# Computing the projections and convolutions of five output blocks ahead of time, beside blocks that have no output, and keeping them in device memory

## The chip, the cores and the metric

One Trainium2 chip, all 8 of its cores, one launch. The same program runs on every core on other data, with no exchange between cores. The metric is device time in microseconds of the slowest core.

## The reference, cut to what matters

One layer of a mixer network with batch 4, 8192 tokens and width 1024. Each token passes an RMS norm with shift and scale (`adaln`), then one projection to 3592 columns. Of these, three parts of 512 (`gate_b`, `gate_c`, `h_conv`) form a gated convolution; three parts `q`, `k`, `v` of 512 pass a causal convolution of four taps and a SiLU; `z` gates the result; eight columns give decay and step size per head. Then comes a chunked gated delta rule, which carries a state from chunk to chunk:

```python
def step(state, inp):
    attn_c, u_c, w_c, q_c, k_c, gl_c = inp
    v_new = u_c - jnp.einsum('bhck,bhkv->bhcv', w_c, state)
    o_c = jnp.einsum('bhck,bhkv->bhcv', q_c, state) + jnp.einsum('bhcs,bhsv->bhcv', attn_c, v_new)
    state = state * jnp.exp(gl_c)[..., None, None] + jnp.einsum('bhck,bhcv->bhkv', k_c, v_new)
    return state, o_c
...
y = jnp.concatenate([ya, yb], axis=-1) @ w_out[layer]
x = x + gate_m[:, None, :] * y
h = adaln(x, g_norm_ffn[layer], shift_f, scale_f)
gt, up = jnp.split(h @ w_gate_up[layer], 2, axis=-1)
x = x + gate_f[:, None, :] * ((jax.nn.silu(gt) * up) @ w_down[layer])
```

Only `step` needs the state. Everything ahead of it (norm, projections, convolutions, the gated convolution `ya`, SiLU of `z`) depends on the tokens of a block and a few tokens before it.

## The kernel before, in words

Each core takes one half of a sequence of one batch entry: 4096 tokens of its own, in 8 blocks of 512 (blocks 8 to 15), whose output it writes. Ahead of them it runs 8 blocks (0 to 7) over the half before, for their state alone: norm, projections of `k` and `v`, their convolutions, and the delta rule without output. For cores with the first half a mask sets that state to zero. Blocks 0 to 7 are called pre blocks here, 8 to 15 own blocks.

A generator `order()` yields steps such as `("proj", b, t, h)`, and every engine's program walks this one list and issues its part of each step. So the order on each of the five engines, SP's DMA queue among them, is fixed by that list, and each engine works strictly in it; `weave` merges lists evenly. The steps of a block are:

- `norm`, `norm_x`, `norm_T`: square sums on ScalarE (L1617), a root on GpSimd (L1080, L1026), scaling on ScalarE (L1623), 32 transposes on TensorE (L565), evictions to `h1T` on ScalarE (L1636) and VectorE (L1248).
- `proj(b, t, h)`: one group of 8 matmuls of 512 columns (L576), for `k` (t = 1), `v` (2), `q` (0); evictions by ScalarE (L1647) and VectorE (L1260) into `qkvp`. `ab`: 32 small matmuls (L603).
- `z_gate` and `gate_b`: 4 groups each by token (L582); `proj_h`, `proj_c`: 4 groups each (L576); `conv_k`, `conv_v`, `conv_m`: convolutions as matmuls with diagonal weights (L617, L628, L789). Pre blocks have none of these but `conv_k` of `k` and `conv_v`.
- `ksq`, `sumsq`, `k_tok`, `scal0` to `scal3`: squares (L1666), sums and the scalar chain of decays; `rows` (L665), `decay` and, in own blocks, `attn`: matmuls L672 to L697, exponentials on ScalarE (L1709, L1717, L1721), products on VectorE (L1363, L1369, L1372) that give `M`.
- lanes: `M` is stored to device memory (SP, L948), read back by 16 x 16 diagonal blocks (L957), inverted on VectorE (L1387 to L1437), stored (L965) and read back into `T` (L971). These steps are `lane_in`, `lane`, `lane_out`, `lane_T`.
- the body of the chunks: `base`, then `merge_y` and `merge_t` on three levels (L705, L708, L719, L726), then `st_p`, `st_v`, `st_s` (L740, L749, L766), and `st_o` in own blocks; the four chunks follow each other three slots apart. It needs `T`.
- own blocks: `o_T` (8 transposes a chunk, L811, eviction L1777), `out_proj` (L822), the residual (L1559, from `x` loaded again by L942), a second norm, then the feed-forward part: `ffn_g`, `ffn_u` (44 groups of 8, L576) and `ffn_down` (176 matmuls, L851).

Pre block b: `proj_kv(b)` is woven with the lanes of block b - 1 and the end of the body of b - 2 (this is the first part of `A`); then preparation and decays of b with the body of b - 1. Blocks 0 to 5 also carry two jobs each of the conditioning matmuls (`ada`, L555), blocks 2 to 7 the folding of gates into weights (`fold`, VectorE L1235), and blocks 0 to 6 the casting of weights in device memory (`cast`, GpSimd's queue).

Own block b: `proj_kv(b)` with `o_T` of b - 1, `out_proj` and the second norm of b - 1, `z`, convolutions, `h`, `c`, `b`, decays; then the feed-forward part of b - 1, woven with lanes and body of b. Block 8 has this without an output ahead of it, and `proj_kv(9)` is woven into its body. This document calls what lies between the last `ffn_down` of one own block and the first `ffn_g` of the next the section.

Weights stream through a ring of four slots of 1 MB (L884). In the pre blocks slots 0 and 1 hold the weights of `k` and `v`, slots 2 and 3 the conditioning weights.

## Time and profile before

| what | us |
|---|---|
| median of 3 runs | 2705.52 |
| the three runs | 2696.85, 2964.52, 2705.52 |
| span of the profiled execution, slowest core | 2695.0 |
| spans of the 8 cores in it | 2666.7 to 2695.0 |
| TensorE busy in it | 2347.2 (87%) |
| VectorE, ScalarE, GpSimd busy | 1323.5, 981.4, 284.8 |

The profile lists for every engine when it was busy, what ended its idle time, and the clock granted to TensorE (1.0 is 2.4 GHz, 0.5 is 1.2 GHz). TensorE's busy time counts each matmul to its modelled end, so that matmuls in a row are best priced from start to start. All rows are of core 0, the slowest. The execution's time beside its span is not listed apart; the fastest of the three runs lies 1.9 us above the span.

### The profile page before, as it was taken

How to read it: one execution, taken by the hardware profiler on the slowest of the kernel's cores; microseconds unless marked ns; L12 is line 12 of the kernel's file. 1: busy time of each engine (PE TensorE's matmuls, PEld its weight loads, DVE VectorE, ACT ScalarE, POOL GpSimd, SP SyncE). 2: the span in 40 equal slices, each digit the busy share in tenths (PEclk: the TensorE clock that was granted, in tenths of full speed). 3: DMA queues.
4: the chain of work that ended last, by engine and by line, in shares of the span. 5: the costliest groups of instructions: out<-in, count | busy, mean ns of one | idle time of the engine just before them, and what ended most of it. 6: DMA issues, size and time to landing. Idle time of an engine off the chain costs nothing.

```text
span 2695.0 us, 49166 instructions; the slowest of 8 cores (2666.7 to 2695.0 us)
## 1 busy us (share of the span) xinstructions
PE 2347.2 (87%) x15796; PEld 1281.9 (48%) x16040; DVE 1323.5 (49%) x2785; ACT 981.4 (36%) x1661; POOL 284.8 (11%) x573
## 2 busy tenths in 40 slices
PE   4778877767786899999999999999999999999898
PEld 2434544445554454454545445454544545454443
DVE  1236656566567445534634553563455356345512
ACT  1433454434543442352244225224422522441221
POOL 2200011000001110111011010101101010110100
PEclk9888888978797999999999999999999999999999
DMA  8844577555423326444463544446354444625434
GB/s 196 179 113 138 140 185 191 133 131 142 128 84 88 110 83 187 147 137 142 126 189 89 183 138 143 142 126 189 87 176 143 147 142 126 197 80 154 164 115 132
DMA packets 361171, 380.29 MB, mean 141 GB/s; under 512 B 80944, under 2 KB 314672, under 8 KB 360928
## 3 DMA queue, kind: packets, MB, share of 16 engines
q1 hardware_dynamic: 350688, 355.78, 43.1%
q0 software_dynamic: 10240, 21.35, 6.0%
q8 instruction: 142, 2.33, 0.4%
q14 instruction: 101, 0.83, 0.1%
HBM read 364.35 MB, written 52.95 MB: 155 GB/s over the span
## 4 chain that ended last, share of the span: by engine, by line
PE 59%; DMA 12%; DVE 10%; issue 8%; SPq 5%; ACT 4%; POOL 1%; DVEq 1%; ACTq 0%; POOLq 0%
PE ps L576 24%; PE ps L851 9%; PE ps L582 4%; PE ps L822 4%; SPq L971 3%; DMA ring<-wout_bf 3%; PE ps L555 3%; PE ps L617 2%; DMA arena<-w_down 1%; PE ps L708 1%; DMA arena<-b_bc 1%; PE ps L565 1%; DMA ring<-w_ada 1%; DMA arena<-lane_dr 1%; PE ps L628 1%
## 5 line engine op out<-in xcount | busy, mean ns | idle before, releaser
L576 PE MATMUL ps<-arena,ring 128*128 128x512 bf16 x2746 | 625.1, 380 | 5.4 <-DVE arena L1248 1.5
L576 PE MATMUL ps<-h1T,ring 128*128 128x512 bf16 (+1 forms) x1817 | 417.4, 378 | 21.6 <-DVE h1T L1248 10.5
L576 PEld LDWEIGHTS ps<-arena,ring 128*128 128x128 bf16 x2816 | 269.7, 98 | 302.0 <-issue 3.9
L851 PE MATMUL ps<-ring,arena 128*128 128x512 bf16 x1363 | 327.8, 384 | 2.1
L576 PEld LDWEIGHTS ps<-h1T,ring 128*128 128x128 bf16 x1888 | 179.4, 100 | 208.0 <-issue 32.1
L1787 ACT ACTIVATE arena<-ps 128x512 f32<-128x512 f32 x176 | 104.3, 597 | 431.5 <-PE ps L576 431.4
L1565 DVE TENSOR_TENSOR arena<-ps,arena 128x512 bf16<-128x512 f32 x176 | 121.3, 689 | 227.0 <-PE ps L576 212.1
L851 PEld LDWEIGHTS ps<-ring,arena 128*128 128x128 bf16 x1408 | 133.5, 99 | 139.3 <-issue 8.1
L1449 DVE TENSOR_TENSOR arena<-ps,cmb 128x512 bf16<-128x512 f32 x192 | 131.4, 686 | 94.7 <-PE ps L708 93.4
L1026 POOL TENSOR_TENSOR st<-st,prm 128x1 f32<-128x1 f32 (+2 forms) x192 | 163.7, 853 | 28.7 <-POOL st L1080 0.8
L555 PE MATMUL ps<-ring,arena 128*128 128x512 f32 x224 | 106.3, 630 | 39.4 <-DMA ring<-w_ada 39.3
L708 PE MATMUL ps<-arena 128*128 128x128 bf16 x768 | 83.2, 237 | 59.3 <-DMA arena<-lane_dr 44.6
L1647 ACT ACTIVATE arena<-ps 128x512 bf16<-128x512 f32 (+1 forms) x82 | 48.1, 586 | 223.8 <-PE ps L576 223.8
L1260 DVE CAST arena<-ps 128x512 bf16<-128x512 f32 (+1 forms) x82 | 55.4, 676 | 149.5 <-PE ps L576 149.1
L822 PE MATMUL ps<-ring,arena 128*128 128x512 bf16 x496 | 111.7, 379 | 11.8 <-DMA ring<-wout_bf 5.4
L582 PE MATMUL ps<-ring,h1T 128*128 128x512 bf16 x487 | 115.9, 379 | 2.1 <-issue 0.7
L708 PEld LDWEIGHTS ps<-arena 128*128 128x128 bf16 x768 | 63.3, 107 | 105.4 <-issue 80.8
L1080 POOL TENSOR_SCALAR st<-st 128x1 f32<-128x1 f32 x96 | 20.9, 218 | 863.2 <-ACT xsb L1617 862.4
L1738 ACT ACTIVATE arena<-arena 128x512 bf16<-128x512 f32 x64 | 40.3, 629 | 181.1 <-DVE arena L1497 181.1
L617 PE MATMUL ps<-arena,diagq 128*128 128x512 bf16 x367 | 100.1, 398 | 5.1 <-issue 2.1
L726 PE MATMUL ps<-arena 128*128 128x128 bf16 x768 | 80.4, 232 | 18.1 <-DVE arena L1484 10.5
L1617 ACT ACTIVATE xsb<-xin 128x1024 bf16<-128x1024 f32 x64 | 67.2, 1050 | 65.8 <-DMA xin<-x_pre 57.5
(203 smaller groups left out, 3424.5 us busy)
## 6 DMA issues: line engine op xcount, KB each, us to landing
ring<-wgu_bf SPq DMA_DIRECT2D x80, 1024.0 KB, 6.8
ring<-win_bf SPq DMA_DIRECT2D x59, 1024.0 KB, 7.1
ring<-wdn_bf SPq DMA_DIRECT2D x32, 1024.0 KB, 6.7
xin<-x_own SPq DMA_DIRECT2D x48, 512.0 KB, 6.3
ring<-w_ada SPq DMA_DIRECT2D x10, 2048.0 KB, 10.5
xin<-x_pre SPq DMA_DIRECT2D x32, 512.0 KB, 6.2
ring<-wout_bf SPq DMA_DIRECT2D x16, 1024.0 KB, 14.7
out<-arena SPq DMA_DIRECT2D x32, 512.0 KB, 3.4
```

What stands on the lines that cost most here:

```text
L555: mm = pe.matmul(t[:], lhsT=crep[:, kc, :], rhs=src[:, kc, :], start=(kc == 0), stop=(kc == 7))
L576: mm = pe.matmul(t[:, 0:n], lhsT=wt[:, kc, j * P:(j + 1) * P], rhs=hT[:, kc, c0:TB], start=(kc == 0), stop=(kc == 7))
L582: mm = pe.matmul(t[:], lhsT=h1T[:, kc, c * P:(c + 1) * P], rhs=wt[:, kc, :], start=(kc == 0), stop=(kc == 7))
L617: mm = pe.matmul(bank[:], lhsT=diagq[:, cc, tap, :], rhs=qkvp[:, cc, 5 + tap:5 + tap + TB], start=(tap == 0), stop=(tap == 3))
L708: mm = pe.matmul(hs(t, h), lhsT=c4(M[set_of(b)], c)[:, h, :], rhs=c4(T, c)[:, h, :], start=not add, stop=not add or h == 3)
L822: mm = pe.matmul(t[:], lhsT=mixT[:, kc, tt * P:(tt + 1) * P], rhs=rtile(("o", b, hf))[:, kc, :], start=(kc == 0), stop=(kc == 7))
L851: mm = pe.matmul(psk(("fd", b, hf, tt))[:], lhsT=actT[:, J, tt * P:(tt + 1) * P], rhs=rtile(("d", b, hf, G))[:, j, :], start=(J == 0), sto ...
L971: sp.dma_start(out=T[16 * k:16 * k + 16, :, :].rearrange("p a (b c) -> p (a b) c", b=4)[:, :, 16 * k:16 * k + 16], in_=bass.AP(lane_dr.ten ...
L1026: pool.tensor_tensor(out=ap, in0=ap, in1=bass.AP(half.tensor, half.offset, [list(half.ap[0]), [0, n]]), op=ALU.pow).then_inc(*done)
L1449: dve.tensor_tensor(out=c4(W, c), in0=ps3(("y", b, c, lvl)), in1=bch(cmb[:, lvl - 4, :]), op=ALU.mult).then_inc(*W_dve.tick(b, c, lvl))
L1565: dve.tensor_tensor(out=actT[:, J, :], in0=psk(("fu", b, J))[:], in1=sl[:, J % 2, :], op=ALU.mult).then_inc(*fa_dve.tick(b, J))
L1787: act.activation(out=sl[:, J % 2, :], in_=psk(("fg", b, J))[:], func=AF.Silu).then_inc(*fs_act.tick(b, J))
```

## The change

The part of own blocks 8 to 12 that needs no state (norm, `q`, `k`, `v`, `z`, `h`, `c`, `b`, their convolutions and `ya`), called the front here, runs ahead: that of block 8 beside pre block 5, of 9 beside 6, of 10 beside 7, of 11 in block 8's place before the body of 7 ends, of 12 beside the body of 8. Each front writes 20 pieces of 128 x 512 bf16 (four each of `q`, `k`, `v`, `ya`, `z`) into staging tiles (5 tiles for blocks 8 to 10, 8 tiles for 11 and 12) and from there to device memory (`e_store`, 20 DMAs of 128 KB a block). When the block comes up, five DMAs of 512 KB bring it back (`e_load`). The few halo columns that block 8 needs of block 7 are no longer taken from block 7; instead the last 128 tokens of block 7 are loaded, normalised and projected once more for 4 columns (`hx_*` steps), which also removes `q`, `h`, `c` of block 7's last 128 tokens. The fronts' weights use ring slots 2 and 3 alone, since slots 0 and 1 keep those of `k` and `v` until block 12's front. The 12 conditioning jobs after the first four fall on blocks 0 to 4 instead of 0 to 5, the weight casts on blocks 0 to 8 instead of 0 to 6.

```diff
--- before.py
+++ after.py
@@ emit() @@
+    NE = 5
+    NEP = 3
+    E0, E1 = nblk_pre, nblk_pre + NE
+    EL = E1 - 1
+    E_dr = [nc.dram_tensor("e_dr%d" % i, [P, 20 * TB], BF, kind="Internal").ap() for i in range(NE)]
+        stg_tiles = ([stg_a[:, i, :] for i in range(3)] + [vnew[:, i, :] for i in range(2)],
+                     [flat(h2T)[:, i * TB:(i + 1) * TB] for i in range(8)])
-        nad = min(nblk_pre - 1, 6)
-        ncb = nblk_pre - 1
+        nad = nblk_pre - NEP
...
-        cast_of = [list(range(NCAST * b // ncb, NCAST * (b + 1) // ncb)) if b < ncb else [] for b in range(nblk_pre)]
+        cast_of = [list(range(24 * b // nad, 24 * (b + 1) // nad)) if b < nad else
+                   list(range(24 + 24 * (b - nad) // (NEP + 1), 24 + 24 * (b - nad + 1) // (NEP + 1))) for b in range(nblk_pre + 1)]
@@ load() and the plan @@
+            slot = 2 + turns[0] % 2 if early(key[1]) and key[0] in ("pj", "z", "h", "c", "b") else turns[1] % NSLOT
...
-        load(("pj", LP, 0), win_src(G_Q), cast_a, lambda: pj_mm.at(LP, 0, 3))
-        load(("h", LP), win_src(G_H), cast_a, lambda: h_mm.at(LP, 3))
-        load(("c", LP), win_src(G_C), cast_a, lambda: c_mm.at(LP, 3))
+        for b in range(E0, E1):
             load(("pj", b, 0), win_src(G_Q), cast_a, lambda b=b: pj_mm.at(b, 0, 3))
             load(("z", b), win_src(G_Z), cast_a, lambda b=b: z_mm.at(b, 3))
             load(("h", b), win_src(G_H), cast_a, lambda b=b: h_mm.at(b, 3))
             load(("c", b), win_src(G_C), cast_a, lambda b=b: c_mm.at(b, 3))
             load(("b", b), win_src(G_B), cast_a, lambda b=b: gb_mm.at(b, 3))
...
@@ prep_steps(), early_norm(), early_front() @@
+            if early(b):
+                out = [("ab_x", b), ("scal0", b)] + [("ksq", b, t, h) for t in (1, 0) for h in range(4)]
...
+        def early_norm(e):
+            n = norm_steps(e, 0)[0]
+            return ([("hx_load",), ("gap",), ("hx_norm",), ("hx_x",), ("hx_T",)] if e == E0 else []) + n
+
+        def early_front(e):
+
+            def pj(t):
+                return ([("hx_proj", t)] if e == E0 else []) + [("halo_in", e, t)] + [("proj", e, t, h) for h in range(4)] + [("halo_out", e, t)]
+
+            z = [("z_gate", e, c) for c in range(NT)]
+            one = pj(0) + z[:2] + [("conv_k", e, 0, h) for h in range(4)] + pj(1) + z[2:]
+            one += [("conv_k", e, 1, h) for h in range(4)] + pj(2) + [("ab", e)] + [("conv_v", e, c) for c in range(NT)]
+            two = [("hx_proj", 3), ("hx_proj", 4)] if e == E0 else []
+            for j in range(4):
+                two += [("proj_h", e, j), ("proj_c", e, j)]
+            two += [("u_in", e), ("u_halo", e), ("conv_m", e, 0), ("conv_m", e, 1)]
+            for c in range(NT):
+                two += [("gate_b", e, c)] + ([("conv_m", e, c + 1)] if 1 <= c < 3 else []) + ([("gate_y", e, c - 1)] if c else [])
+            return with_stores(one), with_stores(two + [("gate_y", e, 3)])
@@ order() @@
+                if e >= E0:
+                    lanes, body, end = late
+                    one, two = early_front(e)
+                    k = len(body) * len(one) // (len(one) + len(two))
+                    at = prep.index(("sumsq", b))
+                    A = weave(proj_kv(b), extra[:n], casts[:2], lanes, tail, early_norm(e))
+                    A += [("norm_T", e, 0, kp) for kp in range(4)]
+                    A += weave(one, prep[:at], extra[n:], casts[2:4], body[:k])
+                    A += weave(two, prep[at:] + dec, casts[4:], body[k:], [("gap",)] + nxt_n) + nxt_T
...
+            yield from weave(tail + [("e_load", b, 0), ("e_load", b, 2), ("e_load", b, 1)], lanes, early_norm(E0 + NEP), casts[:1])
+            yield from [("norm_T", E0 + NEP, 0, kp) for kp in range(4)]
+            yield from weave(one, body, casts[1:])
+            yield from weave(two, prep + dec, end, [("e_load", b, 3), ("e_load", b, 4)] + early_norm(EL))
+            yield from [("norm_T", EL, 0, kp) for kp in range(4)]
+            lanes, late = chunk_steps(b, 3)
+            one, two = early_front(EL)
+            yield from norm_later(weave(one + two, lanes + late))
...
+                if early(b):
+                    yield from ld[:2] + weave([("e_load", b, 0), ("e_load", b, 2), ("e_load", b, 1)], [("o_T", p, c) for c in range(NT)] + late)
+                    yield from ld[2:] + [("e_load", b, 3), ("e_load", b, 4)]
+                    yield from weave(ops + [n2[7]] + n2T, prep + dec)
@@ sync_program() @@
+            def e_store(e, i):
+                sp.wait_ge(*(yn_dve.at(e, i - 12) if 12 <= i < 16 else z_act.at(e, i - 16) if i >= 16 else
+                             v_act.at(e, i - 8) if i >= 8 else ck_act.at(e, 1 - i // 4, i % 4)))
+                r, k, _ = stg_of(e, i)
+                sp.dma_start(out=E_dr[e - E0][:, i * TB:(i + 1) * TB], in_=stg(e, i)).then_inc(*stg_out[r][k].dma(e, i))
+
+            def e_load(b, i):
...
+                sp.dma_start(out=flat((kT[0], qT, v[0], yn, zs)[i]), in_=E_dr[b - E0][:, i * 4 * TB:(i + 1) * 4 * TB]
+                             ).then_inc(*(kT_in, qT_in, v_in, yn_in, zs_in)[i].dma(b))
```

What it does to the order, at three places. In all rows the names are tiles: `ps` is PSUM, `arena` the SBUF area of most tiles, `ring` the weight slots. Ahead of the change, TensorE in pre block 6, from `ab` (L603) on: `conv_k` (L617) of block 6 is woven with the body of block 5 (L705, L708, L719, L726).

```order
L603 MATMUL ps<-wab,h1T 128x8 x32
L766 MATMUL ps<-arena 128x128 x4
L617 MATMUL ps<-arena,diagq 128x512 x4
L705 MATMUL ps<-identb 128x512
L708 MATMUL ps<-arena 128x128 x4
L617 MATMUL ps<-arena,diagq 128x512 x4
```

After it, the same place (`ab` is L767, the body's first merge L877 and L880, `conv_k` L786, `z_gate` L723):

```order
L767 MATMUL ps<-wab,h1T 128x8 x32
L938 MATMUL ps<-arena 128x128 x4
L708 MATMUL ps<-identb,xsb 128x128 x32
L718 MATMUL ps<-h1T,ring 128x512 x24
L877 MATMUL ps<-identb 128x512
L880 MATMUL ps<-arena 128x128 x4
L718 MATMUL ps<-h1T,ring 128x512 x8
L786 MATMUL ps<-arena,diagq 128x512 x4
L891 MATMUL ps<-arena 128x128 x4
L898 MATMUL ps<-arena 128x128 x4
L723 MATMUL ps<-ring,h1T 128x512 x16
```

The 32 transposes and three of the four `q` groups of block 9 now stand ahead of the first merge of block 5's body, and groups of 8 matmuls stand between the merges.

TensorE in the section ahead of block 9's feed-forward part, from the square sums of block 10 (L643) to the first decay, before: `k_tok` (L651) and the scalar chain (L658, L659, L665) are woven with `proj_h` and `proj_c` of block 10.

```order
L643 MATMUL ps<-onesb,arena 128x1 x32
L651 MATMUL ps<-identb,arena 128x128 x4
L576 MATMUL ps<-h1T,ring 128x512 x16
L658 MATMUL ps<-sc,cst 128x16
L659 MATMUL ps<-sc,cst 128x16
L576 MATMUL ps<-h1T,ring 128x512 x8
L651 MATMUL ps<-identb,arena 128x128 x4
L576 MATMUL ps<-h1T,ring 128x512 x16
```

After, the whole section up to the first decay (`o_T` is L983, `out_proj` L994, square sums L815, `k_tok` L823, chain L830 and L831, `rows` L837, first decay L844):

```order
L983 MATMUL ps<-identb,arena 128x128 x32
L994 MATMUL ps<-ring,arena 128x512 x48
L815 MATMUL ps<-onesb,arena 128x1 x32
L823 MATMUL ps<-identb,arena 128x128 x4
L994 MATMUL ps<-ring,arena 128x512 x16
L830 MATMUL ps<-sc,cst 128x16
L831 MATMUL ps<-sc,cst 128x16
L823 MATMUL ps<-identb,arena 128x128 x12
L837 MATMUL ps<-identb,split 48x128 x3
L844 MATMUL ps<-cmb,identb 128x512
```

The projection groups between these steps are gone; the last output projection stands behind the square sums.

SP's DMA queue in the section ahead of an own block, before (each row with the semaphores that it waits for; L1009 stores the output, L942 loads `x` again):

```order
L1009 DMA out<-arena 128x1024 [waits s_fin_dve]
L942 DMA xin<-x_own 128x1024 [waits s_xs_act] x2
L942 DMA arena<-x_own 128x1024 [waits s_yn_dve,s_ys_dve,s_fin_act] x2
L884 DMA ring<-wout_bf 128x8x512 [waits s_fold1_out,s_fold0_out,s_fd_mm]
L884 DMA ring<-wout_bf 128x8x512 [waits s_fold1_out,s_fold0_out,s_pj_mm]
```

After (L1214 stores the output, L1113 loads `x`, L1177 is `e_load`):

```order
L1214 DMA out<-arena 128x1024 [waits s_fin_dve]
L1113 DMA xin<-x_own 128x1024 [waits s_x1_dve] x2
L1177 DMA arena<-e_dr 128x2048 [waits s_stg10_out,s_stg11_out,s_stg12_out,s_stg13_out,s_p_mm]
L1177 DMA arena<-e_dr 128x2048 [waits s_stg14_out,s_stg15_out,s_stg16_out,s_stg17_out,s_v_mm]
L1177 DMA arena<-e_dr 128x2048 [waits s_stg12_out,s_stg13_out,s_stg14_out,s_stg15_out,s_o_mm]
L1214 DMA out<-arena 128x1024 [waits s_fin_dve]
L1113 DMA arena<-x_own 128x1024 [waits s_fin_act] x2
L1177 DMA arena<-e_dr 128x2048 [waits s_stg10_out,s_stg11_out,s_stg12_out,s_stg13_out,s_ot_mm]
L1177 DMA arena<-e_dr 128x2048 [waits s_stg10_out,s_stg11_out,s_stg16_out,s_stg17_out,s_ot_mm]
L1053 DMA ring<-wgu_bf 128x8x512 [waits s_cast_g,s_fd_mm]
L1119 DMA m_dr<-arena 128x512 [waits s_M_dve,s_m_in] x4
```

Five loads of 512 KB stand between the loads of `x` and the next weights; `k` and `q`, which `ksq` needs, are the first and third of them.

## Rows read from the trace of the kernel before

**Rows 1.** The page, the span in 40 slices (67.4 us each): TensorE busy, its granted clock.

```profile
PE   4778877767786899999999999999999999999898
...
PEclk9888888978797999999999999999999999999999
```

**Rows 2.** Busy time by stretch of the span; columns in the first line.

```profile
core 0: us, PE busy (x) PEld busy (x) DVE busy (x) ACT busy (x) POOL busy (x), PEclk, DMA share, GB/s
484.00:569.00 85.00, 60.23 (x500) 37.93 (x504) 51.91 (x122) 36.55 (x63) 8.48 (x17) 0.84 0.60 142
569.00:647.00 78.00, 56.36 (x483) 35.98 (x483) 49.66 (x119) 36.41 (x63) 7.44 (x14) 0.78 0.44 106
647.00:731.00 84.00, 61.10 (x579) 42.86 (x584) 52.28 (x126) 37.62 (x69) 4.03 (x12) 0.80 0.47 148
731.00:913.00 182.00, 141.93 (x1158) 87.61 (x1174) 119.77 (x282) 69.67 (x120) 17.98 (x32) 0.89 0.31 92
913.00:989.00 76.00, 72.37 (x568) 41.18 (x575) 26.93 (x58) 44.74 (x77) 10.04 (x17) 1.00 0.31 93
1361.00:1460.00 99.00, 94.12 (x690) 51.15 (x700) 35.99 (x70) 47.94 (x83) 14.65 (x24) 1.00 0.53 159
1460.00:1597.00 137.00, 128.44 (x765) 65.57 (x778) 77.66 (x153) 37.43 (x60) 11.20 (x26) 1.00 0.44 135
2535.00:2570.00 35.00, 20.29 (x130) 11.40 (x130) 13.89 (x21) 16.44 (x22) 6.38 (x14) 0.90 0.77 250
```

**Rows 3.** Timeline of TensorE, block 7: start, us, line, tiles, count, idle before.

```profile
658.64 3.62 PE L576 MATMUL ps<-h1T,ring 128*128 128x512 bf16 x16
...
675.08 0.57 PE L705 MATMUL ps<-identb 128*128 128x512 bf16 x1
683.53 0.58 PE L708 MATMUL ps<-arena 128*128 128x128 bf16 x4 [7.88 <-DMA arena<-lane_dr]
```

**Rows 4.** Timeline of the DMA queue (SPq) in block 7.

```profile
646.19 0.32 SPq L948 DMA_DIRECT2D m_dr<-arena  x1
...
672.68 8.38 SPq L971 DMA_DIRECT2D arena<-lane_dr  x8
```

**Rows 5.** Timeline of TensorE in block 6.

```profile
592.53 1.03 PE L603 MATMUL ps<-wab,h1T 128*128 128x8 bf16 x32
...
598.79 0.38 PE L708 MATMUL ps<-arena 128*128 128x128 bf16 x4 [2.87 <-DMA arena<-lane_dr]
```

**Rows 6.** Timeline of the DMA queue (SPq) in block 6.

```profile
567.65 0.32 SPq L948 DMA_DIRECT2D m_dr<-arena  x1
```

**Rows 7.** Timeline of TensorE in the last block, before its feed-forward part.

```profile
2535.29 1.50 PE L811 MATMUL ps<-identb,arena 128*128 128x128 bf16 x24
...
2540.95 6.96 PE L822 MATMUL ps<-ring,arena 128*128 128x512 bf16 x31 [2.41 <-ACT arena L1777]
...
2564.59 3.57 PE L565 MATMUL ps<-identb,xsb 128*128 128x128 bf16 x32 [6.45 <-ACT xsb L1623]
2569.66 1.87 PE L576 MATMUL ps<-arena,ring 128*128 128x512 bf16 x4 [1.50 <-DVE arena L1248]
```

**Rows 8.** Timeline of the DMA queue (SPq) in the same stretch.

```profile
2534.80 0.81 SPq L884 DMA_DIRECT2D ring<-wgu_bf  x1
...
2541.21 1.61 SPq L942 DMA_DIRECT2D xin<-x_own  x2
```

**Rows 9.** Timeline of VectorE in the same stretch.

```profile
2550.24 1.29 DVE L1559 TENSOR_TENSOR arena<-ps,xin 128x512 f32<-128x512 f32 x2 [6.08 <-DMA xin<-x_own]
```

**Rows 10.** Timeline of ScalarE in block 10, scalar chain and decays.

```profile
1421.41 0.30 ACT L1681 ACTIVATE sc<-sc 128x32 f32<-128x32 f32 x1
...
1442.00 0.58 ACT L1709 ACTIVATE arena<-ps 128x512 f32<-128x512 f32 x1
...
1461.06 0.59 ACT L1721 ACTIVATE arena<-ps 128x512 f32<-128x512 f32 x1
```

**Rows 11.** DMA issues: KB each, median us from issue to landing.

```profile
m_dr<-arena SPq DMA_DIRECT2D x64, 128.0 KB, 1.8
```

522 lines of the change are left out of this document (353 added, 169 removed).

## The prediction

> **What bounds the kernel now.** I read the span in slices first. The reader is to see that TensorE is busy 9 tenths from slice 15 on, at full clock, and only 4 to 8 tenths in the slices before, where the clock also dips to 0.7 to 0.9 [rows 1]. The own blocks are bound by TensorE; the pre blocks are not. The table by stretch says how far. In a steady own block the section takes 99 us with TensorE busy 94, and the feed-forward part 137 us with 128 busy, clock 1.00; pre blocks 5, 6 and 7 take 85, 78 and 84 us with TensorE busy 60, 56 and 61, at a clock of 0.78 to 0.84, VectorE and ScalarE under two thirds [rows 2]. So something there waits on a chain. The timeline of block 7 shows one: TensorE issues the first half of `base`'s merge, then stands 7.9 us until the lanes come back from device memory [rows 3]. From the store of the last `M` to the first merge of that body 37.3 us go by [rows 3, 4], and 31.1 us in block 6 [rows 5, 6]. I call this the lane floor and take 34 us. The rest of a pre block, from first merge to the last store of `M`, is the body: 646.2 - 598.8 = 47.4 us in block 6 [rows 4, 5]; the three periods less 34 give 48 on average.
>
> **Prices.** 16 matmuls of 512 columns take 3.62 us with the last one's 0.38 [rows 3]: 0.216 us from start to start. 24 of 128 columns take 1.50 us with the last one's 0.22 left out: 0.056 each [rows 7]. `ab` takes 1.0 us [rows 5]. These are at full clock. A front is then 224 projection matmuls, 48.4 us; 32 convolution matmuls of 512 columns, 6.9; 64 and 48 of 128 columns, 6.3; 32 transposes, 1.8; `ab`, 1.0: 64.4 us. A pre block without it is 64 projection and 16 convolution matmuls of 512 (17.3 us), 64 of 128 for `conv_v` (3.6), `ab` and transposes (2.8), decays, merges and state (about 17): 41 us. That is 41 us of work in 82: by bare work there are 40 us a block to fill, which is the case for the change.
>
> **What is moved, and what it costs early.** Up to block 8's `o_T`, five fronts come in (322 us), and out go block 8's own front (64.4), `k`, `v`, `q` of block 9 with transposes and `ab` (23.5) and the 96 matmuls of 128 columns of block 7 (5.4). The halo steps add some 5 us. Net 234 us of TensorE work. Later 3 x 64.4 and 41 us leave.
>
> *Pre blocks 5 to 7.* The order says where the work goes. The lane floor can hide only what stands ahead of the first merge in TensorE's queue: transposes for b (1.8), `k` and `v` of b (13.8), `ab` (1.0), transposes for the front (1.8): 18.4 us, where 16.6 stood before. Nearly nothing of the front fills this hole, since base's merge stands right behind the third `q` group and TensorE works in order. Also the front's norm must now run inside the floor: two loads of `x` into two buffers, twice, which fits in about 30 us. So 34 us stay. The rest, 41 + 64.4 - 18.4 = 87 us, goes with the body. In a steady feed-forward part TensorE does 125 us of work by these prices in 137 (0.91), with dense work that has no stores, no two-slot weight ring and half as many chain steps to the same work. I take 0.88: 99 us. A period is 34 + 99 = 133, against 82.3 now: +50.7, three times: +152. Ends: 0.91 and a floor of 31 give 126.6 (+133); if nothing of the body's idle time is filled, 48 + 64.4 = 113 and 147 a period (+194). Block 5 has its two conditioning jobs ahead of its `ab`, and they move to blocks that have as much work for their time; no term. The halo steps (a load, a norm, 160 small matmuls) stand in one floor: +10 (5 to 15).
>
> *Block 8's stage.* Now 182 us [rows 2]. After: the floor again, 34, with nothing to hide; then body 7, preparation of 8 and front 11 (27 + 62.6 = 90 us of work, 102 at 0.88); transposes of front 12 alone, 4; then front 12 with lanes and body of 8 (79 us of work, 90). Sum 230: +48. Ends +33 (0.91, floor 31) and +66 (0.82).
>
> *Stores.* 20 stores of 128 KB a front; the same size lands in 1.8 us now [rows 11], five staging tiles against pieces that come every 2 to 4 us. I cost them at nothing; the 0.88 covers a wait. If a store took 7 us, each piece behind it would wait and the stage would lose 2 us a piece.
>
> *Clock.* The granted clock is 1.00 (2.4 GHz) over the steady section and 0.78 to 0.84 over the pre blocks, a mean of both levels [rows 2]. I price the denser bodies at full clock, by the steady rows, and nothing for it elsewhere in this stage; at 0.80 four bodies would take some 90 us more, which is part of rival 2. The Trainium skill ("TensorE: Matmul & The Clock Gate", Part 1) says that the throttled state is the default one and that activity releases it. By that rule the idle end of each floor would also leave the start of each body at 1.2 GHz, some 8 us over four bodies on top of my sum.
>
> **What it gives back.** Sections of blocks 9 to 12. The last block shows a section without a next block: from `o_T` at 2535.3 to the first feed-forward matmul at 2569.7, 34.4 us with TensorE busy 20 [rows 2, 7]. Two waits make it: the residual waits for `x`, issued 5.9 us after `o_T` behind an output store and landed 9 us later [rows 8, 9], and the norm's chain behind the last output projection. In the new sections the same stands, plus: `e_load` of `k`, `v`, `q` behind `x` (1.5 MB; at the 250 GB/s of this stretch [rows 2] they land 17 to 22 us in), then 8 squares, square sums, the last output projection, the scalar chain and four decays. From chain start to last exponential 40 us pass now, the decays alone 20 [rows 10], both stretched by projections between; alone I put the decays at 16 us, behind the norm. 34.4 + 16 = 50 us. Ends: 42 (ScalarE's work alone, 16.4 us [rows 2] plus 8 x 0.63, 16 x 0.6 and the scalars, with little idle) and 56. Block 9: 76 - 50 = 26; blocks 10 to 12: 99 - 50 = 49 each, 147. Transposes and loads of the next norm leave three feed-forward parts: 5. Against this, the third and fourth weight of the feed-forward part are now issued behind the lane loads, and TensorE's idle section may lower the clock at its start: 2 us a block, 8. Gain 170 (146 to 210).
>
> **The sum.** +152 + 10 + 48 - 170 = +40 us on the span of 2695.0. The span is 10.5 us under the median of the runs; I carry the difference over to it: 2705.5 + 40 = 2745 us, 1.5% more. A measurement of this kernel tells about 2% from no change, so this is "same" by a little.
>
> **Rivals.**
> 1. *The dense work fills the body's idle time and shortens the sections fully.* All the better ends: +133 + 5 + 33 - 210 = -39, 2666 us. For it: 40 us of idle time a block and low clock to win back [rows 2]; a steady feed-forward part at 0.91 with a chain woven in. Against: the floors stay, and the sections are a chain of loads, norm and decays. Below 2651 it takes a floor that shrinks as well.
> 2. *Slower: in the pre blocks the front's time adds to the chain's instead of hiding it.* The place is the body of blocks 5 to 7 and of block 8's stage: TensorE works in order, each merge waits for VectorE or ScalarE, whose queues now hold evictions of the front too, and each wait also holds up what stands behind. Price: +194 + 10 + 66 with the sections' worst, -146: +124, 2829 us. It decides from a body of about 105 us (my 99): then the change passes +2%. For it: block 5, the one of the three that also starts with conditioning matmuls, is the longest [rows 2]. Against: the body's chain has four chunks side by side, so a wait of 1 to 2 us finds 1.7 us groups to cover it.
> 3. *Not what it says.* That the weights' two-slot ring holds back every front: slot by slot, only `b`'s load comes late (its slot is free after the last `h` group, three groups ahead), 4 us a front, 20 in all. This is within the 0.88 and gives 2765 if it comes on top.
>
> **Chances and range.** Forecast (2745, own range 2710 to 2780, rival 3 included) 0.47; rival 1 0.23; rival 2 0.30. Below 2651.4 lies some 0.14 of the whole (most of rival 1's lower half); above 2759.6 rival 2 but for 0.04 and 0.12 of the forecast: 0.38; between 0.48. Range 2640 to 2825.
>
> **What would show each step.** Right: bodies of blocks 5 to 7 at 95 to 105 us with a clock near 1.00, periods near 133; a first merge still 31 to 37 us behind the last store of `M`, TensorE idle 10 us and more ahead of it; block 8's `o_T` 200 to 215 us later than 913; sections of blocks 9 to 12 near 50 us, TensorE busy half of them, ending on decays and norm; from block 13 on periods of 236 as now. Wrong: a floor under 25 us, bodies under 92 or over 108, `o_T` of block 8 less than 170 or more than 250 us later, sections of 40 or of 60 us, waits of ScalarE for the staging stores.

## The result and the profile after

The changed kernel takes 2875.6 us (median of 4 runs, 2860.9 to 3054.8), the kernel before 2711.0 beside it: a ratio of 1.062 (95% interval 1.055 to 1.068). It is slower by 6%. One of the four runs (3054.8) and one of the kernel before (2964.5) fell into a state in which some cores are granted a lower clock; all ratios in this document leave such runs out. I had forecast 2745 us, with a range up to 2825. The profiled execution's slowest core is core 2 with a span of 2877.3 us; before it was 2695.0.

This is the page, TensorE's busy share and its granted clock in 40 slices of 71.9 us:

```profile
PE   5888776687979587859989889799999999999888
...
PEclk9778888897989797969979979889999999999999
```

Before, 9 stood in nearly every slice from 15 (944 us) on [rows 1]. Now it takes until slice 27 (1870 us): the stage goes on to slice 17, slice 18 (from 1223 us, a 5) is the section of block 9, and the 8s and 7s with a clock of 0.7 up to slice 26 are the thin sections. This is the table by stretch, core 2: blocks 5, 6 and 7, then the sections of blocks 9, 10 and 13:

```profile
core 2: us, PE busy (x) PEld busy (x) DVE busy (x) ACT busy (x) POOL busy (x), PEclk, DMA share, GB/s
...
513.00:674.00 161.00, 120.11 (x1038) 72.18 (x1050) 66.69 (x150) 66.16 (x112) 20.13 (x43) 0.86 0.49 132
674.00:827.00 153.00, 123.06 (x905) 71.90 (x918) 67.45 (x146) 67.07 (x114) 19.23 (x40) 0.85 0.48 129
827.00:967.00 140.00, 116.73 (x909) 69.03 (x922) 67.84 (x148) 59.24 (x102) 15.57 (x30) 0.91 0.49 129
...
1226.00:1302.00 76.00, 44.17 (x309) 26.09 (x310) 24.14 (x58) 32.87 (x54) 8.95 (x15) 0.64 0.36 116
...
1437.00:1496.00 59.00, 44.89 (x302) 25.85 (x304) 24.52 (x53) 31.61 (x52) 6.29 (x13) 0.68 0.50 165
2021.00:2120.00 99.00, 95.45 (x693) 52.52 (x704) 35.90 (x70) 47.99 (x84) 14.74 (x25) 0.98 0.51 160
```

Blocks 5 to 7 take 161, 153 and 140 us, where they took 85, 78 and 84 [rows 2]. TensorE is busy 117 to 123 of them and not 56 to 61, so it is denser, but 23 to 41 us of each are still idle and the clock is 0.85 to 0.91. A thin section takes 59 us at a clock of 0.68, block 9's 76 with TensorE busy 44. Block 13's section is as before.

What TensorE waited for from the last store of `M` of block 4 to block 8's `o_T` (us in total, times, longest):

```profile
PE ps L708 <- ACT xsb L1892: 32.4, 7, 11.0
PE ps L718 <- DMA ring<-win_bf: 21.5, 4, 8.2
PE ps L912 <- ACT arena L2014: 20.8, 5, 9.4
...
PE ps L961 <- POOL arena L1349: 6.7, 2, 4.0
```

The first row is the front's norm (the transposes wait for `xsb`), the second the weight of `b`, the third a state step, the fourth the halo of `u`. The floor of block 6, TensorE, ScalarE and the DMA queue:

```profile
674.46 3.57 PE L708 MATMUL ps<-identb,xsb 128*128 128x128 bf16 x32 [1.79 <-ACT xsb L1892]
...
699.43 0.38 PE L912 MATMUL ps<-arena 128*128 128x128 bf16 x4 [4.20 <-ACT arena L2014]
...
708.93 3.57 PE L708 MATMUL ps<-identb,xsb 128*128 128x128 bf16 x32 [4.33 <-ACT xsb L1892]
714.25 6.84 PE L718 MATMUL ps<-h1T,ring 128*128 128x512 bf16 x23 [1.74 <-DVE h1T L1474]
720.92 0.38 PE L877 MATMUL ps<-identb 128*128 128x512 bf16 x1
```

```profile
690.77 1.06 ACT L1875 ACTIVATE xsb<-xin 128x1024 bf16<-128x1024 f32 x1 [5.80 <-DMA xin<-x_own]
...
705.04 1.06 ACT L1875 ACTIVATE xsb<-xin 128x1024 bf16<-128x1024 f32 x1 [3.20 <-DMA xin<-x_own]
```

```profile
671.65 2.72 SPq L1119 DMA_DIRECT2D m_dr<-arena  x2
...
679.63 4.30 SPq L1128 DMA_DIRECT2D lane_m<-m_dr  x8
...
684.52 1.96 SPq L1113 DMA_DIRECT2D xin<-x_own  x2
...
703.35 4.66 SPq L1142 DMA_DIRECT2D arena<-lane_dr  x8
```

The last store of `M` ends at 674.4, the first merge comes at 720.9: 46.5 us, where 31 to 37 stood [rows 3 to 6]. The lanes had been requested by 708.0. TensorE waits for `xsb` until 708.9, does 32 transposes at half clock (3.6 us) and three `q` groups, and only then reaches the merge. ScalarE waited 5.8 and 3.2 us for `x`, which was requested behind the lane loads.

In blocks 1 to 4 there are waits that the kernel before did not have, for the weights of the conditioning jobs:

```profile
PE ps L698 <- DMA ring<-w_ada_final: 14.5, 3, 7.9
...
PE ps L698 <- DMA ring<-w_ada: 6.6, 1, 6.6
```

And the section of block 9, the DMA queue, TensorE and VectorE:

```profile
1220.20 14.73 SPq L1159 DMA_DIRECT2D e_dr<-arena  x4
1235.02 0.88 SPq L1113 DMA_DIRECT2D xin<-x_own  x2
...
1240.65 0.46 SPq L1053 DMA_DIRECT2D ring<-wout_bf  x1
```

```profile
1237.11 1.01 PE L983 MATMUL ps<-identb,arena 128*128 128x128 bf16 x8 [8.02 <-DVE arena L1771]
...
1256.74 10.60 PE L994 MATMUL ps<-ring,arena 128*128 128x512 bf16 x40 [14.14 <-DMA ring<-wout_bf]
```

```profile
1233.84 0.69 DVE L1804 TENSOR_TENSOR arena<-arena,st 128x512 bf16<-128x512 f32 x1 [2.02 <-POOL st L1232]
```

The second half of `w_out` is requested 14 us into the section and TensorE waits 14.1 us for it. Ahead of that the section begins before front 12 has ended. VectorE makes the front's last piece of `ya` (L1804) until 1234.5. SP stores it at 1234.6, as the last of the four stores (L1159), and only behind this store stand the loads of `x` and of `w_out`. VectorE comes to the scaling of block 8's last output chunk (L1771) only then, so TensorE waits 8.0 us for the fourth `o_T`. On all 8 cores block 8's `o_T` take 11 to 12 us from first to last, and 3 us in blocks 9 and 10. In block 10 the start of the first and of the last of the decays' eight groups:

```profile
1471.09 0.38 PE L844 MATMUL ps<-cmb,identb 128*128 128x512 bf16 x1 [0.60 <-DVE rowsT L1611]
...
1490.82 0.61 PE L861 MATMUL ps<-cmb,identb 128*128 128x512 bf16 x1
```

They lie 19.7 us apart, each but the first at half clock.

Cores differ by up to 40 us, so I compare kernels by stage with the mean of the 8 cores of each profiled execution, taken from the traces. The column "M(4) to o_T(8)" is from the last store of `M` of block 4 to block 8's first `o_T`; the last column ends with TensorE's last matmul, 9.6 us before the span's end. Fourteen kernels, the changed one among them, have the same blocks 0 to 4 and store `M` of block 4 at 487 to 498 us (mean 491), so differences under some 8 us in the first column, or about 5 in the others, tell nothing.

| kernel | M(4) stored | periods of blocks 5, 6, 7 | block 8's stage | M(4) to o_T(8) | section 9, sections 10 to 12 | o_T(8) to last matmul |
|---|---|---|---|---|---|---|
| before | 478 | 86, 75, 84 | 187 | 432 | 76, 97 | 1762 |
| after | 498 | 163, 149, 143 | 259 | 713 | 73, 57 | 1631 |

The floors (from the last store of `M` to the first merge that uses it) are 54, 46, 46, 36 and 33 us for `M` of blocks 4 to 8, where they were 32, 31, 38, 30 and 32 before; the last two lie in block 8's stage. The bodies of blocks 5, 6 and 7 are 108, 103 and 97 us, where they were 54, 44 and 46.

### The profile page after: what moved, and what is told of

Its sections match the earlier page's. It is cut to its first block, busy times and chain, and to the rows that moved or that the text cites. A ratio compares the mean times of both kernels' runs of the same rounds, so it can differ in the third digit from the quotient of the medians.

```text
span 2877.3 us, 49749 instructions; the slowest of 8 cores (2835.4 to 2877.3 us)
## 1 busy us (share of the span) xinstructions
PE 2432.5 (85%) x15874; PEld 1318.2 (46%) x16112; DVE 1326.3 (46%) x2791; ACT 990.2 (34%) x1658; POOL 283.7 (10%) x594
## 4 chain that ended last, share of the span: by engine, by line
PE 66%; DVE 9%; DMA 8%; issue 7%; ACT 5%; SPq 3%; POOL 1%; DVEq 0%; ACTq 0%; another core or an unknown queue 0%; POOLq 0%
PE ps L718 30%; PE ps L1023 9%; PE ps L723 4%; PE ps L698 3%; PE ps L994 3%; PE ps L786 2%; PE ps L708 2%; PE ps L880 1%; DMA arena<-w_ada 1%; PE ps L800 1%; DMA ring<-win_bf 1%; PE ps L898 1%; DMA ring<-w_ada_final 1%; ACT xsb L1892 1%; SPq L1142 1%
## 5 line engine op out<-in xcount | busy, mean ns | idle before, releaser
L718 PE MATMUL ps<-h1T,ring 128*128 128x512 bf16 x1730 | 431.8, 400 | 45.9 <-DMA ring<-win_bf 21.5
L1023 PE MATMUL ps<-ring,arena 128*128 128x512 bf16 x1366 | 328.9, 388 | 2.3 <-issue 0.2
L1023 PEld LDWEIGHTS ps<-ring,arena 128*128 128x128 bf16 x1408 | 135.1, 100 | 145.3 <-issue 13.3
L698 PE MATMUL ps<-ring,arena 128*128 128x512 f32 x224 | 119.6, 696 | 51.6 <-DMA ring<-w_ada 37.1
L994 PE MATMUL ps<-ring,arena 128*128 128x512 bf16 x496 | 124.4, 411 | 31.5 <-DMA ring<-wout_bf 14.1
L1916 ACT ACTIVATE arena<-ps 128x512 bf16<-128x512 f32 x80 | 47.6, 595 | 236.0 <-PE ps L718 235.7
L1486 DVE CAST arena<-ps 128x512 bf16<-128x512 f32 x80 | 54.9, 686 | 158.0 <-PE ps L718 157.7
L723 PE MATMUL ps<-ring,h1T 128*128 128x512 bf16 x485 | 122.2, 397 | 2.3 <-DMA ring<-win_bf 0.5
L708 PE MATMUL ps<-identb,xsb 128*128 128x128 bf16 x768 | 77.3, 272 | 51.0 <-ACT xsb L1892 46.1
L880 PE MATMUL ps<-arena 128*128 128x128 bf16 x768 | 79.7, 230 | 30.4 <-DMA arena<-lane_dr 19.7
L698 PEld LDWEIGHTS ps<-ring,arena 128*128 128x128 f32 x224 | 49.0, 224 | 113.2 <-issue 113.0
L786 PE MATMUL ps<-arena,diagq 128*128 128x512 bf16 x367 | 96.2, 392 | 4.3 <-issue 1.5
L994 PEld LDWEIGHTS ps<-ring,arena 128*128 128x128 bf16 x512 | 52.2, 104 | 100.5 <-issue 50.9
```

The costliest lines, as they stand in the source:

```text
L698: mm = pe.matmul(t[:], lhsT=crep[:, kc, :], rhs=src[:, kc, :], start=(kc == 0), stop=(kc == 7))
L708: mm = pe.transpose(out=pbk(("xT", b, f, kp))[:, k2 * 512 + tt * P:k2 * 512 + (tt + 1) * P], in_=xsb[:, tt, kc * P:(kc + 1) * P], identity ...
L718: mm = pe.matmul(t[:], lhsT=wt[:, kc, j * P:(j + 1) * P], rhs=hT[:, kc, :], start=(kc == 0), stop=(kc == 7))
L723: mm = pe.matmul(t[:], lhsT=h1T[:, kc, c * P:(c + 1) * P], rhs=wt[:, kc, :], start=(kc == 0), stop=(kc == 7))
L786: mm = pe.matmul(bank[:], lhsT=diagq[:, cc, tap, :], rhs=qkvp[:, row, 5 + tap:5 + tap + TB], start=(tap == 0), stop=(tap == 3))
L880: mm = pe.matmul(hs(t, h), lhsT=c4(M[set_of(b)], c)[:, h, :], rhs=c4(T, c)[:, h, :], start=not add, stop=not add or h == 3)
```

## The experiments

**e1_cond5**, the kernel before with `nad = nblk_pre - 3` for `nad = min(nblk_pre - 1, 6)`.

> The kernel before with one edit: the twelve conditioning jobs over five blocks (2, 2, 3, 2, 3) and not six; casts as before, no front done ahead. Theory A (the 33 us that blocks 0 to 4 of the changed kernel take longer come from the third job in two of them: TensorE waits for its weight through one staging buffer): the median rises by 25 to 33 us, to some 2740, less what block 5 gives back by having no job left (up to 10 us). Rival B (they come from the casts' new places or from the ring's order): within 5 us of 2711.

Ratio 1.011 (1.006 to 1.015). `M` of block 4 is stored at 520 us (+43), block 5 gives back 8, block 8's `o_T` is 37 us late. TensorE's waits for these weights in blocks 1 to 4, nowhere before, are on its core 6:

```profile
PE ps L555 <- DMA ring<-w_ada_final: 9.7, 2, 7.4
...
PE ps L555 <- DMA ring<-w_ada: 4.8, 1, 4.8
```

Theory A holds by the time: all of it is lost in blocks 2 and 4, the two with a third job (+18 and +22 us by the mean of the cores; block 3 +0). It holds only in part by the cause. TensorE's waits ahead of the jobs' matmuls grow by 4 and 10 us there, and the third job's own matmuls keep it busy for 8 us in each; some 10 us are neither. That the changed kernel lost only 13 to 21 us there fits in part its fewer casts in these blocks (e2, e10).

**e2_four**, the changed kernel with

```diff
-    NE = 5
-    NEP = 3
+    NE = 4
+    NEP = 2
```

> The changed kernel with four blocks done ahead, two of them in blocks 6 and 7, two in block 8's stage; the conditioning jobs go over six blocks again. Theory A (a front adds 65 to 70 us to a pre block, the third job costs 33, a section gives back 40): 2876 - 33 - 68 + 40 = 2815 us. Rival B (the terms of the prediction, 51 for a front, none for the jobs, 49 for a section): 2874 us, unchanged.

Ratio 1.039 (1.034 to 1.043), 2818 us. Theory A. `M` of block 4 is stored at 464 us, 13 earlier than before the change, with the old six blocks of jobs and four casts a block. Blocks 6 and 7, the first two with a front, take 163 and 148 us, as 5 and 6 did: the place doesn't matter, a front does.

**e3_wout**, the changed kernel with

```diff
-                    weights(("b", b), 2 if early(b) else NSLOT)
+                    weights(("b", b), (3 if b == EL else 2) if early(b) else NSLOT)
...
+                if i == 0 and b == E0 + 1:
+                    weights(("o", b - 1, 0))
```

> The changed kernel with w_out's second half and the first two weights of block 8's feed-forward part requested as soon as their ring slots are free, ahead of block 9's loads. Theory A (block 9's section is 76 us and not 59 because TensorE waits 14 us for the second half of w_out): the section falls to 60 to 62 us, the whole to 2862. Rival B (norm and decays end as late anyway): the section stays above 71, the whole within 5 us of 2876.

Ratio 1.053 (1.047 to 1.059). Section 9 takes 65 us, 8 less. The 14.1 us wait is gone; TensorE then has all but the last projection in one piece and waits 3.7 and 1.5 us for squares of `k` and `q`:

```profile
1227.28 12.63 PE L994 MATMUL ps<-ring,arena 128*128 128x512 bf16 x48 [0.60 <-ACT arena L2059]
1243.61 0.54 PE L815 MATMUL ps<-onesb,arena 128*128 128x1 bf16 x16 [3.70 <-ACT arena L1940]
1245.69 0.57 PE L815 MATMUL ps<-onesb,arena 128*128 128x1 bf16 x16 [1.54 <-ACT arena L1940]
```

So the cause is right and its price was too high: another wait took 6 of the 14 us. The 8.0 us at the fourth `o_T` stayed. The section is 8 us longer than those of blocks 10 to 12 now, which is what its `o_T` take longer.

**e4_xfirst**, the changed kernel with

```diff
+                    i = A.index(("lane_in", b))
+                    A[i:i] = [("x_load", e + 1, 0, 0), ("x_load", e + 1, 0, 1)]
```

(the norms of fronts 9 to 11 no longer begin with these two loads).

> The changed kernel with one edit: the first two loads of x for the next front's norm are requested ahead of the lane loads of M, not behind the e stores and the lane loads. Theory A (the floors are 45 us and not 34 because the front's norm is the last to arrive at TensorE, and its loads start 10 us late): three floors 7 to 10 us shorter, the whole at 2850. Rival B (the lanes arrive hardly earlier, so something else ends last): floors within 3 us of 47, the whole within 10 us of 2876.

Ratio 1.061 (1.053 to 1.068), `M(4)` to `o_T(8)` 715 us, floors of `M` of blocks 5 and 6 45 and 45. Rival B. ScalarE had `x` 10 us earlier (6 us after the last store of `M`, not 16), but its last two squares stood behind a state step, which waited for VectorE's lane steps.

**e5_fill**, the order of blocks 6 to 8 rewritten:

```diff
+                        A = weave(held, lanes, tail) + now
+                        A += weave(proj_kv(b), extra[:n], casts[:2], body[:k], early_norm(e))
...
+                    A += weave(one, prep + dec, extra[n:], casts[2:], body[k:], [("gap",)] + (nxt_n or early_norm(e + 1)))
+                    tail, held = end, two
```

> The changed kernel with another order in blocks 6 to 8: the second half of a front (its 12 groups of h, c and b and the mixing convolution, 24 us of TensorE work) stands in the next block's lane floor, ahead of k and v, the norms of both blocks run in the bodies, and k and v are projected beside the first merges. Theory A (the front came on top of the period, since all of it stood behind the first merge and its norm lengthened the floor): floors fall from 45 to 34 us, bodies stay at 95 to 105, so 30 to 40 us of three periods go: about 2775 (2750 to 2810). Rival B (the body's chain is what a front lengthens, wherever its groups stand): bodies of 105 to 115, the whole above 2840.

Ratio 1.070 (1.064 to 1.076). Rival B by the time, but by another mechanism: bodies stay at 103 and 104 as A said, floors grow to 62 to 64. TensorE stands in the floor for `c`'s weight, and the merge comes at the end of it (here core 0, `M` stored at 799.0):

```profile
810.76 8.14 PE L721 MATMUL ps<-h1T,ring 128*128 128x512 bf16 x24 [10.56 <-DMA ring<-win_bf]
...
859.92 0.64 PE L880 MATMUL ps<-identb 128*128 128x512 bf16 x1
```

**e6_fill2**, the same with `c`'s weight requested at the front's `ab` and the lane steps behind the eight `h` and `c` groups:

```diff
-                        A = weave(held, lanes, tail) + now
+                        A = weave(held[:9], tail) + weave(held[9:], lanes[5:]) + now
...
+            def ab(b):
+                if early(b):
+                    weights(("h", b), 2)
```

> The kernel of the run e5_fill (second half of a front in the next lane floor) with its two faults mended: c's weight is requested right after the front's ab and not behind the M stores (TensorE waited 10.6 us for it in each floor), and VectorE's lane steps stand behind the eight h and c groups, not scattered among them (they began 29 us into the floor and took 14). Theory A (these two made the floors 62 us): floors of 34 to 42 us with TensorE busy for 24 us of them, bodies as there (103), so some 24 us less in three periods: 2830 (2800 to 2850). Rival B (evictions of the front on VectorE and ScalarE hold the lane chain wherever they stand): floors above 52 us, the whole above 2870.

Ratio 1.050 (1.044 to 1.056), 2844 us; `M(4)` to `o_T(8)` 693 us. TensorE is now dense until deep in the floor (`M` stored at 777.6 on core 4), but its end is norm and eviction again, and the floors are 45 to 47 us:

```profile
809.74 1.01 PE L711 MATMUL ps<-identb,xsb 128*128 128x128 bf16 x8 [4.19 <-DVE arena L1797]
...
819.58 3.25 PE L721 MATMUL ps<-h1T,ring 128*128 128x512 bf16 x8 [5.79 <-DVE h1T L1481]
822.67 0.38 PE L880 MATMUL ps<-identb 128*128 128x512 bf16 x1
```

Bodies stay at 105 and 107, periods at 152. The 20 us won come from block 5 (-31), whose front hands its second half to the next block; blocks 6 and 7 lose 12. Neither theory: the floor is filled, and the period is no shorter.

**e7_cover**, the changed kernel with `conv_v` moved:

```diff
-            one += [...] + pj(2) + [("ab", e)] + [("conv_v", e, c) for c in range(NT)]
+            one += [...] + pj(2) + [("ab", e)]
...
-            two += [("u_in", e), ("u_halo", e), ("conv_m", e, 0), ("conv_m", e, 1)]
+            two += [("u_in", e), ("u_halo", e)] + [("conv_v", e, c) for c in range(NT)] + [("conv_m", e, 0), ("conv_m", e, 1)]
```

> The changed kernel with one edit in the fronts: the four conv_v groups (3.6 us of TensorE work) stand between the last c group and the mixing convolution, so that b's weight and u's halo have longer to arrive. Theory A (TensorE's waits for b's weight, 21.5 us, and for the halo, 2.7 to 4 us a body, are on the path): 3 to 4 us less in each of five fronts, the whole at 2860. Rival B (they only take the place of waits on the merges' chain): within 5 us of 2876.

The runs gave no ratio; two of them took 2835.5 and 2839.8 us, and the spans are 2810 to 2835 us by core, against 2835 to 2877. `M(4)` to `o_T(8)` falls by 26 us to 686, 2 to 8 us in each period, 13 in block 8's stage. Theory A, and more than it asked: it had 15 to 20 us in five fronts. TensorE's waits in this stretch:

```profile
PE ps L708 <- ACT xsb L1892: 34.6, 7, 11.0
...
PE ps L718 <- DMA ring<-win_bf: 2.4, 1, 2.4
```

**e8_warm**, the changed kernel with filling matmuls.

```diff
+            def warm(t, n):
+                for _ in range(n):
+                    pe.matmul(t[:], lhsT=identb[:], rhs=bch(identb[:]), start=True, stop=True)
```

> The changed kernel with matmuls of 512 columns that nobody reads, put where TensorE waits: 4 to 16 ahead of the transposes of the norms, 6 ahead of the first projection and 4 ahead of the first merge in the floors of blocks 5 to 8; 4 and 8 ahead of the last output projections, 12 ahead of the first decay and 2 ahead of the others in the sections of blocks 9 to 12. They only keep the engine busy. Theory A (the granted clock fell because TensorE stood idle, and the half clock costs time there): clock of the sections 0.9 and more where it was 0.68, sections of 52 to 55 us for 59, the stage of blocks 5 to 8 20 us shorter, the whole at 2830. Rival B (what is paid for is the chain, the clock falls in its idle time): sections still 57 or more, the whole within 10 us of 2876 or above.

Ratio 1.056 (1.050 to 1.062). Blocks 5, 6, 7 and the section of block 10, on its slowest core:

```profile
509.00:670.00 161.00, 123.20 (x1076) 73.22 (x1076) 67.26 (x151) 66.24 (x112) 20.07 (x43) 0.91 0.49 132
670.00:820.00 150.00, 126.99 (x953) 71.47 (x953) 66.22 (x145) 65.80 (x113) 17.92 (x38) 0.90 0.47 129
820.00:963.00 143.00, 124.34 (x958) 69.91 (x956) 67.85 (x147) 60.11 (x103) 17.21 (x33) 0.93 0.48 128
1431.00:1486.00 55.00, 45.00 (x346) 24.25 (x344) 24.21 (x53) 31.39 (x52) 6.34 (x13) 0.91 0.52 177
```

The clock rose from 0.86, 0.85, 0.91 to 0.91, 0.90, 0.93, and from 0.68 to 0.91. The periods did not move (164, 149, 143 by the mean of the cores), sections fell by 2 us to 55. Rival B for the stage. But the filling took only a part of the half clock away: by the clock's records (mean of the cores) it held for 48, 38 and 29 us of the three periods in the changed kernel and still for 38, 24 and 18 us in this one. What the rest of it costs this run doesn't tell. In the section the filling stands in the way of what it speeds up: 12 of them take 4.5 us, then the decays' groups lie 12.2 us apart and not 19.7 (some 14 and 22 with the last one's own time):

```profile
1465.70 4.45 PE L689 MATMUL ps<-identb 128*128 128x512 bf16 x12
1469.99 0.38 PE L855 MATMUL ps<-cmb,identb 128*128 128x512 bf16 x1
...
1482.19 0.39 PE L872 MATMUL ps<-cmb,identb 128*128 128x512 bf16 x1
```

**e18_warmsec** filled only the waits of the sections.

> The changed kernel with matmuls that nobody reads in the sections of blocks 9 to 12 alone, sized to the waits that stand there: 10 ahead of the first output projection (2.2 us), 6 ahead of the square sums (1.3), 12 ahead of the transposes of the rows (2.6) and 3 ahead of the first decay (0.6). Theory A (the half clock in the decays, 22 us for 14, is what makes a section 57 us): sections of 50 to 52 us and a clock above 0.9 in them, the whole 20 to 25 us faster. Rival B (behind the decays the norm's chain ends as late, or the waits are needed elsewhere): sections of 55 us and more.

Ratio 1.062 (1.053 to 1.070), sections of 56 us. The clock came to 0.80 and fell again during the decays, so the half clock was not taken away and the run doesn't tell A from B.

```profile
1420.00:1476.00 56.00, 47.50 (x335) 26.86 (x333) 24.61 (x53) 31.49 (x52) 6.08 (x13) 0.80 0.50 173
```

**e9_floor**, e4_xfirst with

```diff
+                    first, body = body[:6], body[6:]
...
+                    ends = [s for s in tail if s[0] != "gap"]
+                    A = weave(proj_kv(b), extra[:n], casts[:2], ends + lanes[5:], early_norm(e))
+                    A += weave([("norm_T", e, 0, kp) for kp in range(4)], first)
```

> The kernel of the run e4_xfirst (x requested ahead of the lane loads) with two moves in the floors of blocks 5 to 7: the last state steps of the block before last (the tail) stand ahead of VectorE's lane steps, and the first six steps of the body stand beside the transposes of the front's norm, ahead of its q groups. Theory A (with x there early, ScalarE's squares of the front's norm still stood behind a state step that waited for VectorE's lane steps, and the merges behind three q groups): floors of blocks 5 and 6 fall from 46 to 36 to 39 us, 15 to 25 us in all, the whole at 2855. Rival B (the lanes themselves end last): floors above 43, the whole within 10 us of e4_xfirst.

Ratio 1.064 (1.059 to 1.070). The floors fall from 54, 46, 46 to 42, 39, 41 us, and TensorE now waits at the merge for the lanes themselves (`M` stored at 802.1):

```profile
833.66 1.01 PE L712 MATMUL ps<-identb,xsb 128*128 128x128 bf16 x8 [3.77 <-ACT xsb L1896]
...
843.27 0.58 PE L884 MATMUL ps<-arena 128*128 128x128 bf16 x4 [8.17 <-DMA arena<-lane_dr]
```

But the bodies grow from 108, 103, 97 to 115, 113, 106, and `M(4)` to `o_T(8)` is 719 us, 6 more than after. Theory A is right on what ended the floors, short of its 36 to 39 us, and wrong on what that is worth: the whole is no faster than e4_xfirst.

**e10_casts** and **e16_spread**, the kernel before with other places for its casts; this is e16's edit, in e10 the list is `[4] * 6 + [12, 12]`.

```diff
-        cast_of = [list(range(NCAST * b // ncb, NCAST * (b + 1) // ncb)) if b < ncb else [] for b in range(nblk_pre)]
+        cast_n = [4] * 6 + [6, 6, 12]
+        cast_of = [list(range(sum(cast_n[:b]), sum(cast_n[:b + 1]))) for b in range(nblk_pre + 1)]
```

> The kernel before with one edit: its casts of the weights as the run e2_four has them for blocks 0 to 5 (four a block, the rest in blocks 6 and 7), not seven a block. Theory A (in blocks 0 to 4 the changed kernel's 21 us, mean of the cores, are +34 from the third conditioning job and -13 from fewer casts): M of block 4 is stored 10 to 15 us earlier, the whole at 2698 if blocks 6 and 7 don't take it back. Rival B (the casts cost nothing): within 3 us of 2708.

Ratio 1.005 (1.003 to 1.007). `M` of block 4 comes 11 us earlier, blocks 6 and 7 with 12 casts each take 94 and 100 us for 75 and 84, where block 6 had seven before and block 7 none. Theory A, with its condition: they take back more than it all.

> The kernel before with one edit: its 48 casts as 4 in each of blocks 0 to 5, 6 in blocks 6 and 7 and 12 in block 8's stage, not 7 in each of blocks 0 to 6. Theory A (a cast costs more the more of them stand in a block; in e10_casts 3 fewer a block gave 11 us over blocks 0 to 4 and 12 in a block took 16 to 19): 5 to 10 us faster than before, 2700. Rival B (blocks 6 to 8 take back what 0 to 5 give): within 3 us of the kernel before.

Ratio 0.996 (0.994 to 0.998), 2691.3 us against 2702.8, 11 us less. Theory A. It is the one version here that is faster than both kernels, though by less than the 2% that I call a change.

**e11_all** is e3, e7 and e9 together.

> The changed kernel with the edits of e3_wout (8 us by the mean of the cores), e7_cover (26 us) and e9_floor (20 us by its theory). If they add up: 2876 - 54 = 2822, block 8's o_T 45 us earlier. If they share one idle time: above 2840. By the theory that a front's 64 us of TensorE work costs about as much in the stage and a section gives back 38, no such mending brings it below the kernel before: a result of 2711 or less would refute that.

Ratio 1.046 (1.042 to 1.050), some 2827 us, between the two values expected and nearer to the 2822 of parts that add up. It is e3's and e7's parts that do (38 us of span by the mean of the cores, and this kernel has 43). `M(4)` to `o_T(8)` is 687 us, e7's 686: e9's part, for which 20 us were expected, adds nothing. Section 9 takes 64.

**e12_all3**, e11 with `NE = 3`, `NEP = 1`.

> The kernel of the run e11_all with three blocks done ahead, one of them in block 7 and two in block 8's stage; the conditioning jobs go over seven blocks. Theory A (a front costs more where it goes than a section gives back, and the third job 34 us): from five fronts to four the time fell by 57 us, 34 of them the jobs, so 2822 - 34 - 2 x 23 = 2742, still above the kernel before. Rival B (with the floors and the weights mended a front pays): 2700 or less.

Ratio 1.028 (1.023 to 1.033), 2772 us. Rival B falls. It is 30 us above A's figure; 18 of them are block 8's period (155 us for e11's 137), where 12 casts stand and not 6.

**e13_latecast**, the changed kernel with `cast_of` empty for blocks 5 to 7 and 24 casts woven into front 12.

> The changed kernel with one edit: the 24 casts of the gate and up weights, six each in blocks 5, 6, 7 and 8, all stand in the last part of block 8's stage, beside front 12. Theory A (a cast beside a front costs 1.3 us and more, as 12 of them cost 16 to 19 us in a pre block of the run e10_casts): periods of blocks 5 to 7 6 to 10 us shorter each, the last part longer by less than that sum. Rival B (casts cost nothing beside a body that waits for other things): periods within 3 us.

Ratio 1.075 (1.071 to 1.079). Periods 160, 146, 141 (3, 3 and 1 us less): rival B there. The last part of block 8's stage takes 20 us more and its floor 11.

**e14_half** and **e17_eighth**, the changed kernel with

```diff
-                for kc in range(8):
+                n = 4 if halved[0] else 8
+                for kc in range(n):
```

in the projections of a front (1 for 4 in e17_eighth).

> The changed kernel with half of the front's projections left out: 4 of the 8 matmuls of each of a front's 28 groups (the sum over half of the input channels is not computed), all evictions, convolutions, stores and waits as they were. That is 24 us of TensorE's work less in each of five fronts. Theory A (a period is TensorE's work plus waits that the work doesn't cover): block 8's o_T comes 110 us earlier or more, each period shrinks by 20 us or more. Rival B (a chain of norms, evictions and merges sets the period and the work hides in it): 60 us or less in all, under 12 us a period.

Ratio 1.026 (1.023 to 1.030). Blocks 6 and 7 on core 6:

```profile
632.00:762.00 130.00, 95.81 (x806) 59.87 (x806) 66.53 (x146) 65.94 (x114) 19.17 (x40) 0.87 0.57 150
762.00:892.00 130.00, 101.40 (x810) 61.74 (x810) 68.11 (x148) 58.99 (x102) 16.12 (x31) 0.83 0.53 141
```

> The changed kernel with one of the 8 matmuls of each of a front's 28 groups left (the sum over seven eighths of the input channels is not computed), everything else as it was: 42 us of TensorE's work less in each of five fronts. Theory A (work passes to the period at the same three quarters all the way): periods of blocks 6 and 7 near 115 us, block 8's o_T 160 us earlier, and what stays above the kernel before, some 35 us a period, is the front's norm, its evictions and the order. Rival B (below half of the work the chain sets the period): periods of 122 us and more, block 8's o_T under 125 us earlier.

Ratio 1.011 (1.004 to 1.017). The same blocks on core 7:

```profile
624.00:740.00 116.00, 83.98 (x722) 55.03 (x722) 66.15 (x146) 65.23 (x113) 18.56 (x40) 0.79 0.63 167
740.00:858.00 118.00, 84.54 (x726) 54.60 (x726) 67.32 (x147) 58.38 (x102) 15.79 (x31) 0.80 0.59 155
```

| projections left | periods 5, 6, 7 | block 8's stage | M(4) to o_T(8) |
|---|---|---|---|
| 8 of 8 | 163, 149, 143 | 259 | 713 |
| 4 of 8 | 143, 128, 127 | 223 | 622 |
| 1 of 8 | 133, 117, 118 | 211 | 578 |

By the prediction's price (0.216 us a matmul) the first step takes away 5 x 24.2 = 121 us of TensorE's work and the time falls by 92: 76% passes. So theory A is the nearer one, short of its 110. The second takes away 91 and gives 44: 48%. Block 8's `o_T` is 147 us earlier than after (135 without blocks 0 to 4), between e17's theories; the periods of blocks 6 and 7 are within 3 us of theory A's 115. The slope falls most in block 8's stage, where 35% of the second step passes, against 57% in the three periods. It also understates the work a little: TensorE's time at half clock in period 7 went from 29 to 40 to 43 us, as the engine had less to do. With 22 us of the front's 64 left, the periods of 6 and 7 are still 38 us longer than before the change, and even this kernel, which does seven eighths less in a front's projections, is 1.1% slower than the one before.

**e15_thin**, `[:, 0:32]` of each stored piece.

> The changed kernel whose stores of a front's pieces carry 32 columns in place of 512, with the same number of requests at the same places (blocks 8 to 12 then load other data of the same size, so the output isn't the reference's). Theory A (the prediction's: stores cost nothing): block 8's o_T within 6 us. Rival B (their traffic delays weights and lanes): 10 us earlier or more.

`M(4)` to `o_T(8)` 711 us for 713; ratio 1.058 (1.053 to 1.062). Theory A, for the bytes of the stores: their requests stand at the same places in SP's queue as before, with the same waits ahead of them.

## Why the prediction was wrong

The mean of the cores gives +171 us (the slowest core +182), the prediction +40.

| term | predicted | measured |
|---|---|---|
| blocks 0 to 4 | 0 | +21 (13 by the mean of 14 kernels) |
| blocks 5 to 7, halo in | +162 | +210 |
| block 8's stage | +48 | +71 |
| what comes back | -170 | -130 |

None of the four terms came out better than forecast. The mechanism failed at one step above all: that a front's work fills the body's idle time, while the floor stays as it is, so that a period grows by 51 us. It grew by 76 (halo included), 74 and 59 us, for 64 us of work.

1. **"So 34 us stay" was wrong.** The floors of blocks 5 to 7 are 54, 46 and 46 us, 8 of the first for the halo; in the rows shown and in e4's the front's norm and transposes end them. Of the 48 us by which these blocks exceed the forecast, 33 are floors and 12 bodies, the rest is the base. It was the wrong unit too: e9 made the floors 39 to 42 and the bodies grew by what they gave, e6 filled one with work and the period stayed. What adds up is the period.
2. **"They move to blocks that have as much work for their time; no term" was wrong.** A third job in a block costs 18 to 22 us (e1), some 8 of it its own matmuls and 4 to 10 the wait for its weight, which comes through one staging buffer. Over blocks 0 to 4 this is 43 us. The changed kernel lost 13 to 21 there; fewer casts hid 11 to 15 us of the difference (e10, e16), the rest of it is open. Block 5, rid of its two jobs, gave back 8.
3. **The body at 0.88** came out near: 103 and 97 where 99 was said, 108 in block 5. Its reason was weak. 87 us of work by full-clock prices in 97 to 108 us hid a wait for `b`'s weight, which I put at 4 us a front in rival 3 and which with the halo's is 5 (26 us over five, e7): rival 3's wait was there.
4. **Block 8's stage**: I counted one floor of 34 and nothing between norm and front 12. Front 12 beside the lanes and the body of 8, for which I took 90 and 4, took 115: 33 of floor and 82 of body. The first floor and body were 36 and 108, for 34 and 102. The ends that I gave were added up wrong as well: by their own terms they are +39 and +62, not +33 and +66.
5. **Rival 2 gave the time, in part by luck.** It had a period of 147 from a floor of 34 and a body of 113 whose idle time nothing fills; blocks 6 and 7 took 149 and 143, but from floors of 46 and bodies of 103 and 97. By its own sign, a body of about 105 us and more, only block 5's 108 is there. That the front's time adds to the period is right at the full front and not as a rule: 76% of the first half of its projections passes to the end, 48% of the next part (e14, e17), and 38 us a period stay with almost none. Rival 2's 2829 lacked some 48 us: 6 in blocks 5 to 7, 5 in block 8's stage, 16 of what comes back and 21 in blocks 0 to 4.
6. **The sections.** 57 us where 50 was said; 40 us back in each of three, not 49. The 16 us for the decays were 22 on core 2, at half clock. "2 us a block" for it was too little; e8 had them in 14 us. What a section would be at full clock throughout stays open, since the filling took time itself (e8) or did not hold the clock (e18). Block 9's gave 3 us and not 26, as it is 16 us longer than the others. 8 of it is `w_out`'s second half (e3), which the look-ahead of two slots puts behind stores and loads. The other 8 are front 12's end: its last products stand on VectorE ahead of block 8's output scaling, and the last `o_T` waits 8.0 us, with e3's edit too. I read this from the rows; no run here moved it.
7. **Right**: the bytes of the stores at nothing (e15), the halo (floor of 5 longer by 8 than the next), later blocks unchanged. The feed-forward parts of blocks 8 to 10 are 9 us shorter in all, for 5. What the stores do to the order is another thing. I had named waits of ScalarE for the staging stores as a sign of being wrong, and they are there: 11.7 us in three waits and 7.4 us in block 9's section, on core 2. In e15 the first are 8.1 us and nothing is gained. And the last store of front 12 holds the loads of `x` and of `w_out` behind it in SP's queue.
8. **The clock in the bodies.** The granted clock stayed at 0.85 to 0.91, not near 1.00. Raising it to 0.90 to 0.93 with filling matmuls changed no period (e8). So either the part of the half clock that they took away cost nothing there, or the filling took what it gave; what the rest costs isn't shown. The Trainium skill ("TensorE: Matmul & The Clock Gate", Part 1) has activity release the throttle. The clock agrees (block 6: 0.85, and 0.90 with the filling); the 8 us over four bodies that I drew from it are not seen by themselves in any run.

So what is shown is that TensorE's own work in a front passes in large part to the end, and that stores' bytes and casts do little. Which chain ties floor and body together, and makes 38 us a period that stay with almost no projections, is open: the front's norm, its evictions and its places in the queues were in every run, and so was most of the half clock.

## What to carry over

Idle time of an in-order engine is no room for new work unless the work stands in the queue ahead of the wait that makes the idle time, and even then the period, and not that one wait, has to shrink: leave out half of the moved work first and read the slope. Before work is moved, price also what makes room for it, here conditioning jobs that cost their load and their matmuls where they went and gave back little where they left. And compare both ends of a move: a section kept its own chain of loads, norm and decays, so 64 us of work taken out bought 40. Last, follow what the moved work leaves at the end of its queue: by the rows, front 12's last product and its store held the next section for 8 us.

## What the runs showed of the hardware

Casts by device-memory DMA beside other work did not cost the same everywhere: 12 in pre block 7, which had none, took 16 us, 12 in place of seven in block 6 took 19 (e10), 24 in one part of block 8's stage 31, and taking six out of a block with a front gave 1 to 3 (e13). Matmuls that nobody reads raised the granted clock of a section from 0.68 to 0.91, and the decays there took 14 us for 22.
